# One order of work for a whole transformer layer, with transposes by DMA

## The diff under test

All streams now go into one call of `run`, and conditions (`when`) hold back what must not start yet. The scheduler picks per engine by rank among what is ready now, and only then across engines by time. Twelve x tiles of the first norm, all 16 of the second, and the transposes of rotated q and k, of attention's output, of the mLSTM output and of k for the backward states go through `dma_start_transpose` on the SP queue; the modulation of those norms is then applied in place. SiLU of the convolution becomes v(1 + tanh v) with v half the convolution's value (the convolution's weights are halved): half of the pieces get the product on VectorE, half on GpSimd. The masks move from GpSimd to VectorE; the gate of the mLSTM output is applied on GpSimd and its scaling on ScalarE, in place of one pass on VectorE. The backward states get a chain of their own. The up projections of the first 8 column blocks are loaded and computed for groups 4, 3 and 2 one by one while the mLSTM goes down through the tiles, and their weights are loaded four times in place of once. x is loaded for the residual straight into its place, and the mixer's activation is done in place.

```diff
+    def dmat(self, out, in_, reads=(), writes=(), dur=2.5, issue=1.15):
...
+
+        self.ops[q].append((waits, fn, (key, 16)))
+        self._commit(tok, reads, writes)
+        t0 = max(self.efree[q], est + 0.06)
+        self.efree[q] = t0 + issue
...
-            best = None
+            cand = {}
             for s in live:
                 t = self.start_of(s[2])
                 if t is None:
                     continue
-                c = (t + s[0] + s[2].rank, s[3])
-                if best is None or c < best[0]:
-                    best = (c, s)
+                e = s[2].eng
+                late = t > self.efree[e] + SOON
+                c = (late, t + s[0] + s[2].rank if late else s[0] + s[2].rank, s[3])
+                if e not in cand or c < cand[e][0]:
+                    cand[e] = (c, t, s)
+            best = min((((t, c[2]), s) for (c, t, s) in cand.values()), key=lambda x: x[0]) if cand else None
...
+    def norm_dma(t):
+
+        si = NCT + t
+        yield Req("sp", when=lambda: si in xn_of)
+        yield Req("sp", [xn_of[si]])
+        kb.dmat(hxT[:, :, t * 128:(t + 1) * 128], xnof[xn_of[si]][:], reads=[xn_of[si]], writes=[("hxr", t)], dur=3.6, issue=2.3)
+        R_xnb.give(xn_of[si])
+
+    def norm_scale(t0, n):
+        hr = [("hxr", t0 + i) for i in range(n)]
+        w = 128 * n
+        for c in range(KC):
+            yield Req("dve", hr + [("scsh", 0), ("scsh", 1)])
+            d_ = hxT[:, c, t0 * 128:t0 * 128 + w]
+            kb.op("dve", lambda e, c=c, d_=d_: e.tensor_scalar(d_, d_, scsh[:, 0, c:c + 1], scsh[:, 1, c:c + 1], ALU.mult, ALU.add),
+                  reads=hr + [("scsh", 0), ("scsh", 1)], writes=[("hxT", t0 + i, c) for i in range(n)], dur=0.17 + w / 3800.0)
...
-        kb.op("act", lambda e: e.activation(dst, ac[:, 0:m], AF.Silu), reads=[ak], writes=[dk], dur=t_act(m, 0, False))
+        tk = R_cth.take()
+        th = bufof[tk]
+        kb.op("act", lambda e: e.activation(th[:, 0:m], ac[:, 0:m], AF.Tanh), reads=[ak], writes=[tk], dur=t_act(m, 0, False))
+        if (j + g) % 2:
+            yield Req("pool", [tk])
+            kb.op("pool", lambda e: e.tensor_tensor(th[:, 0:m], th[:, 0:m], ac[:, 0:m], ALU.mult), reads=[tk, ak], writes=[tk], dur=0.2 + m * 2.1e-3)
+            kb.op("pool", lambda e: e.tensor_tensor(dst, th[:, 0:m], ac[:, 0:m], ALU.add), reads=[tk, ak], writes=[dk], dur=0.2 + m * 2.1e-3)
+        else:
+            yield Req("dve", [tk])
+            kb.op("dve", lambda e: e.scalar_tensor_tensor(dst, th[:, 0:m], 1.0, ac[:, 0:m], ALU.add, ALU.mult), reads=[tk, ak], writes=[dk], dur=t_stt(m))
         R_acc.give(ak)
+        R_cth.give(tk)
...
-    kb.run(sig)
...
+        yield Req("pe", [("kaT", kblk), qk_], banks=2, rings=[R_pT], when=lambda: prog["slot"] == n and xs_done() and T <= PACE * work[0] / WORK + 1)
...
-            yield Req("pool", [pk])
-            kb.op("pool", lambda e: e.tensor_tensor(
+            yield Req("dve", [pk])
+            kb.op("dve", lambda e: e.tensor_tensor(
                 bufof[pk][:].rearrange("p a (g t) -> p (a g) t", g=4), bufof[pk][:].rearrange("p a (g t) -> p (a g) t", g=4),
                 mneg[:, mi, :].unsqueeze(1).to_broadcast([128, 8, 128]), ALU.mult),
-                reads=[pk, ("mneg", mi)], writes=[pk], dur=2.2)
+                reads=[pk, ("mneg", mi)], writes=[pk], dur=0.75)
...
-        yield Req("pe", [yk], banks=1)
-        bt_ = kb.take()
-        transposes(yt, [yk], 4, bt_)
+        yield Req("sp", [yk])
+        kb.dmat(ya[T][:], yt[:], reads=[yk], writes=["ya%d" % T])
         R_yat.give(yk)
...
-    st = [(0.0, load_wout()), (0.0, scale_wout(range(4))), (-0.2, chain()), (-0.1, chain_vw()), (-0.1, chain_kt()), (0.0, slot_lane()), (0.0, slot_lane()), (0.0, slot_lane()), (-0.1, lane(range(0, NT, 2), attn_fin)), (-0.1, lane(range(1, NT, 2), attn_fin)),
+    st = sig + [(0.0, ones()), (0.0, more_pT()), (0.0, load_wout()), (-0.2, chain()), (-0.1, chain_vw()), (-0.1, chain_kt()), (0.0, slot_lane()), (0.0, slot_lane()), (0.0, slot_lane()), (-0.1, lane(range(0, NT, 2), attn_fin)), (-0.1, lane(range(1, NT, 2), attn_fin)),
           (0.0, lane(range(NTT), proj_v)), (0.0, lane(range(NT), proj_o))]
-    kb.run(st)
...
+    def m_ready():
+        return prog["chain"] == len(CH) and ("o", NT - 1) in pdone and ("o", NT - 2) in pdone
...
+    def back_kt():
+        for T in range(NT - 1, 0, -1):
+            yield Req("sp", rings=[R_ktb], when=m_ready)
+            yield Req("sp", qkeys("kT", T), rings=[R_ktb])
+            kk = R_ktb.take()
+            for h in range(4):
+                kb.dmat(bufof[kk][:, h:h + 1, :], kT[:, h, T * 128:(T + 1) * 128], reads=qkeys("kT", T), writes=[(kk, h)], dur=2.2, issue=0.35)
+            kk_of[T] = kk
+
+    def back_chain():
+
+        for T in range(NT - 1, 0, -1):
+            yield from back_step(T)
...
+    def back_step(T):
+        ti = T + NCT
+        yield Req("pe", banks=2, when=lambda: T in vb_of and T in kk_of)
+        kk = kk_of[T]
+        vb = vb_of[T]
+        kkeys = [(kk, h) for h in range(4)]
+        yield Req("pe", kkeys + [vb], banks=2)
+        b2 = state_mm(ti, 1, kk, vb, kkeys)
+        R_ktb.give(kk)
...
+        yield from state_add(ti, 1, b2, "pool")
+        yield Req("act", [("Cst", 1)], rings=[R_cb])
+        ck = R_cb.take()
+        kb.op("act", lambda e: e.copy(bufof[ck][:], Cst[:, 1, :, :]), reads=[("Cst", 1)], writes=[ck], dur=0.62)
+        cb_of[T - 1] = ck
...
+        yield Req("pool", HK + ["og%d" % T])
+        h2 = hs[:].rearrange("p h d -> p (h d)")
+        kb.op("pool", lambda e: e.tensor_tensor(h2, h2, og[T][:], ALU.mult), reads=HK + ["og%d" % T], writes=HK, dur=1.3)
...
-        yield Req("dve", [("fsm", fi, 3)])
+        yield Req("act", [("fsm", fi, 3)], rings=[R_yt])
+        yk = R_yt.take()
         for h in range(4):
-            kb.op("dve", lambda e, h=h, fi=fi, yk=yk: e.scalar_tensor_tensor(bufof[yk][:, h * 128:(h + 1) * 128], hs[:, h, :], fsm[:, fi, 3, h:h + 1],
-                                                                            og[T][:, h * 128:(h + 1) * 128], ALU.mult, ALU.mult),
-                  reads=[(hsk, h), ("fsm", fi, 3), "og%d" % T], writes=[(yk, h)], dur=0.3)
+            kb.op("act", lambda e, h=h, fi=fi, yk=yk: e.activation(bufof[yk][:, h * 128:(h + 1) * 128], hs[:, h, :], AF.Copy, scale=fsm[:, fi, 3, h:h + 1]),
+                  reads=[(hsk, h), ("fsm", fi, 3)], writes=[(yk, h)], dur=0.34)
         R_hs.give(hsk)
...
+        yield Req("sp", [(yk, h) for h in range(4)], rings=[R_ym])
         mk = R_ym.take()
-        transposes(bufof[yk], [(yk, h) for h in range(4)], 4, b)
+        kb.dmat(bufof[mk][:], bufof[yk][:], reads=[(yk, h) for h in range(4)], writes=[mk])
         R_yt.give(yk)
...
     def out_tile(T):
-        yield Req("pe", WOK + ["ya%d" % T], banks=2, when=lambda: T in ym_of and all(k in kb.made for k in WOK))
-        b = kb.take(2)
+        yield Req("pe", WOK + ["ya%d" % T], banks=1, when=lambda: T in ym_of and all(k in kb.made for k in WOK) and prog["fin"] == NT)
+        yield Req("pe", WOK + ["ya%d" % T, ym_of[T]], banks=1)
         mk = ym_of[T]
...
+    def norm2_dma(T):
+        si = NTT + T
+        yield Req("sp", when=lambda: si in xn2_of)
+        yield Req("sp", [xn2_of[si]])
+        kb.dmat(hxT[:, :, T * 128:(T + 1) * 128], bufof[xn2_of[si]][:], reads=[xn2_of[si]], writes=HX(T), dur=3.6, issue=2.3)
+        R_xn.give(xn2_of[si])
+        kb.made.add(("T2", T))
 
...
+    st += [(0.0, more_m()), (0.0, load_xb()), (-0.5, scale_wout(range(0, KC, 2), "dve")), (-0.5, scale_wout(range(1, KC, 2), "pool"))]
+    st += [(-0.2, back_vw()), (-0.2, back_kt()), (-0.3, back_chain())]
...
-    kb.run(st)
...
+    NPRE = NGT
+    loads = [(c, [g]) for g in (4, 3, 2) for c in range(NPRE)] + [(c, [1, 0]) for c in range(NPRE)]
+    loads += [(c, list(range(NG))) for c in range(NPRE, NCG)]
+    up = [(n, g) for n, (c, gs) in enumerate(loads) if c < GROUPS[-1][0] for g in gs]
+    up += [(n, g) for g in range(NG) for n, (c, gs) in enumerate(loads) if c >= GROUPS[-1][0]]
+    upleft = {n: len(gs) for n, (c, gs) in enumerate(loads)}
+
     def load_up():
-        for c in range(NCG):
-            yield Req("pool", rings=[R_wub])
+        for n, (c, gs) in enumerate(loads):
+            yield Req("pool", rings=[R_wub], when=lambda: prog["fin"] == NT)
             w = R_wub.take()
             kb.dma("pool", bufof[w][:], wup_d[c], writes=[w], kbytes=1024)
...
+    def m_done():
+        return ("H2", 0) in kb.made
...
-    up = [(c, g) for c in range(GROUPS[-1][0]) for g in (range(NG) if c else range(NG - 1, -1, -1))]
-    up += [(c, g) for g in range(NG) for c in range(*GROUPS[-1])]
-    upleft = {c: NG for c in range(NCG)}
...
+    def late_lane(fn):
+        yield Req("pe", when=m_done)
+        yield from fn()
+
+    st += [(-0.5, load_up()), (-0.6, more_f()), (0.1, load_down()), (0.2, scale_down()), (-0.5, spread5()), (0.3, load_fn())]
+    for i in range(2):
```

(100 more changed lines are left out.)

431 lines of the change are left out of this document (216 added, 215 removed).

## The program it belongs to

```python
hx = modulate(rmsnorm(x, norm_mix[l]), sh_a, sc_a)
qm, km, vm, om, gates_x, qa, ka, va = project_tokens(hx, w_in[l], qk_conv_w[l], qk_conv_b[l], gate_b[l])
# q_m, k_m: silu(dwconv(qk)); gates: exp input gate, sigmoid forget gate
hm, _, _ = mlstm_bidirectional(qm, km, vm, gates_x, st_f, st_b, True)   # st_f, st_b from the context
y_m = mlstm_merge(hm, om, mlstm_norm[l])                                # norm per head, times sigmoid(om)
y_a = window_attention(apply_rope(qa, cos, sin) * attn_scale, apply_rope(ka, cos, sin), va,
                       ka_c, va_c, attn_sink[l])                        # |i-j| <= 128, all context keys, a sink
x = x + g_a * (jnp.concatenate([y_m, y_a], axis=-1) @ w_out[l])
x = x + g_f * conv_glu(modulate(rmsnorm(x, norm_ffn[l]), sh_f, sc_f),
                       w_up[l], ffn_conv_w[l], ffn_conv_b[l], w_down[l])
# conv_glu: a, val = split(h @ w_up); (gelu(dwconv(a)) * val) @ w_down
return rmsnorm(x, final_norm)
```

## Baseline

| what | us |
|---|---|
| time, median of 3 (1049.62 to 1053.1) | 1052.47 |
| profiled execution, its own time | 1048.59 |
| its span on the slowest core (cores 1031.8 to 1046.8) | 1046.8 |
| TensorE busy, matmuls | 858.4 (82%) |
| VectorE busy | 645.6 (62%) |
| ScalarE busy | 456.8 (44%) |
| GpSimd busy | 334.5 (32%) |
| attention masks on GpSimd, 30 of 2251 ns | 67.3 |
| convolution passes of the mixer on VectorE, one | 0.638 and 0.644 |
| product gelu(a) * val on VectorE, one | 0.577 |
| output store of a tile, issue to landing | 2.7 |

### Its profile

How to read it: one execution, slowest core, us unless ns; L and a number is a source line. 1 busy time by engine, 2 the same in 40 slices (tenths; PEclk the granted TensorE clock), 3 DMA queues, 4 the chain that set the end, 5 groups by cost and what they waited for, 6 DMA issues and landing times.

```text
span 1046.8 us, 18654 instructions; the slowest of 8 cores (1031.8 to 1046.8 us)
## 1 busy us (share of the span) xinstructions
PE 858.4 (82%) x5868; PEld 470.9 (45%) x5868; DVE 645.6 (62%) x1259; ACT 456.8 (44%) x764; POOL 334.5 (32%) x395
## 2 busy tenths in 40 slices
PE   0448975897978862787776999999999999999994
PEld 0325543453444432444443555445554555455551
DVE  0135643676666778878783665556665565667785
ACT  2257633666556532655685443114420243124442
POOL 2123543016456574555552421003210122011111
PEclk9968998899989995888798999999999999999997
DMA  9963199690000024111126542014310233011122
GB/s 160 218 170 101 42 102 138 90 117 1 2 2 1 2 35 88 50 52 61 42 81 111 92 64 48 2 25 77 61 21 1 41 61 61 1 31 61 61 103 99
DMA packets 35741, 67.41 MB, mean 64 GB/s; under 512 B 3136, under 2 KB 19520, under 8 KB 35136
## 3 DMA queue, kind: packets, MB, share of 16 engines
q0 software_dynamic: 27008, 37.79, 24.3%
q1 hardware_dynamic: 8640, 28.43, 8.2%
HBM read 95.60 MB, written 8.39 MB: 99 GB/s over the span
## 4 chain that ended last, share of the span: by engine, by line
PE 61%; DVE 11%; DMA 11%; issue 8%; ACT 4%; POOL 4%; DVEq 0%; POOLq 0%; ACTq 0%; SPq 0%
PE pp L687 40%; PE pp L1613 15%; DMA wada<-w_ada 3%; DMA adst<-w_ada 3%; DMA xbuf<-x 2%; DVE acc L863 1%; DVE yt L1373 1%; ACT pT L1155 1%; PE pp L1150 1%; DVE Cst L1075 1%; PE pp L1179 1%; DMA wout<-w_out 1%; DVE Cst L1081 1%; DVE hsum L1358 1%; DVE acc L867 1%
## 5 line engine op out<-in xcount | busy, mean ns | idle before, releaser
L687 PE MATMUL pp<-hxT,wub 128*128 128x410 bf16 (+3 forms) x1760 | 310.2, 338 | 3.1 <-DMA wub<-w_up 3.1
L687 PEld LDWEIGHTS pp<-hxT,wub 128*128 128x128 bf16 x1760 | 171.9, 98 | 140.1 <-issue 5.5
L1613 PE MATMUL pp<-wdb,gT 128*128 128x512 bf16 x704 | 157.4, 384 | 6.1 <-DVE gT L1576 6.0
L1551 ACT ACTIVATE fac<-pp,ffcw 128x410 f32<-128x410 f32 (+1 forms) x110 | 76.2, 692 | 175.8 <-PE pp L687 175.8
L1618 DVE TENSOR_TENSOR x<-pp,x 128x512 f32<-128x512 f32 x128 | 88.6, 692 | 86.8 <-PE pp L1613 86.7
L1573 ACT ACTIVATE fth<-fac 128x410 f32<-128x410 f32 (+1 forms) x110 | 59.5, 541 | 120.9 <-DVE fac L1566 120.9
L1613 PEld LDWEIGHTS pp<-wdb,gT 128*128 128x128 bf16 x704 | 69.4, 99 | 90.5 <-issue 10.7
L1576 DVE TENSOR_TENSOR gT<-fth,pp 128x410 bf16<-128x410 f32 (+1 forms) x110 | 62.8, 577 | 60.6 <-PE pp L687 53.0
L1155 ACT ACTIVATE pT<-pp 128x1024 bf16<-128x1024 f32 x78 | 75.4, 1030 | 53.2 <-PE pp L1150 52.0
L209 POOL DMA_DIRECT2D wub<-w_up x22 | 12.4, 563 | 219.1 <-PE pp L687 215.9
L1160 POOL TENSOR_TENSOR pT<-pT,mneg 128x1024 bf16<-128x1024 bf16 x30 | 67.3, 2251 | 42.4 <-ACT pT L1155 42.3
(11 more groups left out here) (168 smaller groups left out, 1314.3 us busy)
## 6 DMA issues: line engine op xcount, KB each, us to landing
wub<-w_up POOLq DMA_DIRECT2D x22, 512.0 KB, 5.2
xbuf<-x SPq DMA_DIRECT2D x16, 512.0 KB, 5.5
adst<-w_ada POOLq DMA_DIRECT2D x16, 512.0 KB, 11.1
xb<-x SPq DMA_DIRECT2D x16, 512.0 KB, 3.5
out<-x SPq DMA_DIRECT2D x16, 512.0 KB, 2.7
wdb<-w_down POOLq DMA_DIRECT2D x22, 256.0 KB, 5.1
wada<-w_ada POOLq DMA_DIRECT2D x8, 512.0 KB, 21.8
wq<-w_qk POOLq DMA_DIRECT2D x8, 256.0 KB, 16.0
```

Source lines behind the costliest of these rows:

```text
L687: ins = e.matmul(ps1(b)[:, c0:c0 + n], lhs(k), rhs(k), start=(k == 0), stop=(k == KC - 1))
L1551: kb.op("act", lambda e: e.activation(ac[:, 0:m], ps1(ba)[:, o0 - i0:o1 - i0], AF.Identity, bias=ffcw[:, c, 3:4], scale=ffcw[:, c, 1:2]), ...
L1613: ins = e.matmul(ps1(b), bufof[gk[i]][:, T * 128:(T + 1) * 128], bufof[ws[i]][:, half * 512:(half + 1) * 512], start=(i == 0), stop=(c == ...
```

## Forecast, written ahead of the run

It took TensorE's matmuls to bound the kernel from 571 us on, with no engine full ahead of that. From 1052.5 us it took 78 us (50, 18 and 10) to reach 974 us, range 915 to 1040 us.

## Measured

Run time stayed within half a per cent, up by 0.49%.

| kernel | us, median | ratio to before, 95% interval |
|---|---|---|
| before | 1052.05 | |
| after the change | 1056.76 | 1.0049 [1.0031, 1.0067] |

The change made the kernel 0.5% slower. 974 us had been forecast, with 915 to 1040 as the range.

The account below looks back on a forecast made before the run.

Parts of the forecast that it names:

- transposes by DMA: Transposes moved from TensorE to one in-order DMA queue: no time counted in the sum, as they lie mostly in TensorE's idle time.
- up projections pulled into the hollow: 366 to 576 us, TensorE idle for 86.7 us: 24 pieces of 16 matmuls, 67 us, three quarters hidden, -50 us.
- weights hidden: The chain of waits runs 23.4 us through a load of modulation weights; 18 us hidden beside other work, -18 us.
- interleaving and masks: Attention interleaved with the convolution lanes, and masks moved from GpSimd to VectorE: perhaps 10 us gained, an estimate.
- The mixer is bound by matmuls: From 571 us on: one piece of 75.14 us, 432 matmuls of 0.174 us; shorter only if work leaves it.
- VectorE as the tight engine of the stage: 366 to 576 us: VectorE would be busy for 176 of 210 us, fitting but tightly, with the mLSTM chain on it.
- The strongest way to the other side: 154 transposes on one DMA queue, 3 us per tile of attention and mLSTM: 96 us lost, about 1070 us; slower 0.13.

## Afterwards

### Why the prediction was wrong

The forecast was 974 us; the kernel took 1056.8 against 1052.1. Main cause of the missing gain: the transposes by DMA in the mLSTM stage, the stretch between the end of attention and the end of the second norm. With these alone put back on TensorE (k of the backward states, the mLSTM output, the second norm) and everything else of the change kept, the kernel takes 1022.2 us, a ratio of 0.9754 [0.9729, 0.978] to the kernel before, in place of 1.0049 [1.0031, 1.0067]: they cost 0.0295 x 1050 = 31 us. The stage took 211.6 us with them and 169.3 without.

Two steps of the prediction failed most. It put the transposes at nothing, since they would lie in TensorE's idle time; they cost 31 us. And it counted 50 us for up projections pulled ahead; they were worth 12 to 14. The whole sum, forecast against measured:

| term | forecast, us | measured, us |
|---|---|---|
| up projections pulled into the hollow | -50 | -12 to -14 |
| everything else (weights hidden -18, interleaving and masks -10) | -28 | -12 |
| transposes by DMA | 0 | +31 |
| sum | -78 | +5 |

The -12 us of everything else are the one execution with neither the stage's DMA transposes nor early pieces, 1033.8 us, against the 1045.8 us that the kernel before took beside it.

Point by point:

- **The mixer is bound by matmuls; only moving work out shortens it.** Right. Its long piece runs at the same 0.174 us per matmul, and the span behind the second norm fell from 482.6 to 451.1 us.
- **24 pieces of up projections, 67 us, pulled into the hollow, three quarters hidden: -50 us.** The term that was furthest off. Only 11 pieces, 176 matmuls, ran before the second norm was over. And they were not free of cost: with the stage's transposes on TensorE the kernel takes 1022.2 us with the early pieces and 1033.8 without, so they are worth 12 to 14 us; with the transposes by DMA 10 us (ratio 1.0148 without them, 1.0049 with). Why so few ran is shown in part. The token groups are worked from the last, 4, down, and a piece needs the second norm of all tiles of its group, so the first began at 474.5 us, 80 us into the stage. But group 4 was normed by 471 us, group 3 by 528 and group 2 by 544, and the third piece, whose weights had landed by 412 us, ran at 533.7 us all the same. Its place in TensorE's order had been fixed when the program was built, and it lay behind work that waited: from 490.4 to 505.4 us TensorE stood idle while inputs and weights of that piece were there. What else held the pieces back isn't settled. The forecast counted the idle time of the whole stage, and not the part of it that the pieces can use.
- **VectorE as the tight engine of the stage (176 of 210 us).** Wrong limit. It was busy for 130 us in that stretch; some 38% of the stage's chain of waits ran through issue and landing of transposes.
- **The wait for modulation weights, -18 us, and -10 us from interleaving attention.** Not seen in the front, the part ahead of the stage, where they were expected: attention ended at 393.9 us, after 387.9 before. The later modulation weights now begin to load at 74 us in place of 132, beside x; the last x load is issued at 125.8 in place of 107.8 us, and TensorE is busy for 24.7 us of the first 105 (46.6 before). With the stage's transposes on TensorE, holding these weights back until x is through brought the end of attention from 392.4 to 384.0 us, but the time only from 1022.2 to 1019.5 us, within the uncertainty, and the stage behind took 174.2 us in place of 169.3. The missing gain is thus explained in part, and the rest of it stays open. What gain there is lies behind: in the execution with neither DMA transposes of the stage nor early pieces the front was 6 us longer than before, the stage 15 us and the mixer 6 us shorter. Which part of the change did that wasn't tested.
- **The transposes taken from TensorE lie mostly in its idle time.** Right, and it counts against the change: put back, all of them keep TensorE busy for 30 us more (850.9 us in place of 821.1), and yet the kernel with all of them back takes 1021.7 us. They freed time that nothing was waiting for, at the price of a longer path for each tile.
- **The strongest way to the other side: 154 transposes on one in-order queue delay each tile by 3 us, 96 us in all.** The mechanism that decided, given too small a chance (0.13 for slower). For the 16 tiles of the mLSTM its size was near: 42.3 us went in the stage, 2.6 us each. For the 16 of attention it was wrong: with the transposes of the front put back too the kernel takes 1021.7 us, against 1022.2, so they cost nothing there.

The mechanism in the stage, as far as the runs show it: the mLSTM goes down through the tiles one after another, and each tile's output projection, second norm and next step hang on transposes. A k transpose of 128 x 128 occupied the queue for 1.1 to 1.25 us (the schedule had been made with an estimate of 0.35), four per tile, ahead of the tile's mLSTM output in the same queue, which then took 3.1 us to land; the second norm's took 4.3 us as the median and up to 13.5. In the kernel before a 128 x 128 transpose on TensorE lasted 0.23 to 0.26 us, and one copy of 0.6 us followed for four. The Trainium skill's page "VectorE: DVE Perf Modes", section "The three transpose paths", gives 390 ns for a 128 x 128 bf16 transpose on TensorE and 1309 ns by DMA. The trace has less than that figure on TensorE; by DMA the issue alone took 1.1 to 1.25 us, and a k tile had landed 3.0 us (median) after the start of its issue, more than twice the figure, which is what a waiting tile sees.

With k alone put back, some 8 us came back of the 31. The chain of waits says where the rest sits: in the changed kernel it passes 35 us through issue in the transposes' queue and 51 us through landings of the mLSTM output and the second norm; with k back on TensorE 3 us and 58 us. So what remains is mainly landing. No run puts back the mLSTM output or the second norm alone, and none keeps the DMA transposes in an order built on their measured times, so how the other 23 us divide between these isn't settled. Load on the DMA engines has a part, but is not the main cause: with all but two of the early pieces gone and each weight loaded once the stage still took 197.5 us with DMA transposes, against 161.7 with neither.

### What to carry to other kernels

A DMA transpose takes work from an engine and puts latency into a path: here 30 us of TensorE's work against landings of 2.2 to 13.5 us. In a serial chain over tiles, where issue and landing are waited for, that cost 31 us, even though all engines looked half idle; ahead of it, the other 62 transposes neither cost nor gained anything that shows in the time. And when work is pulled into idle time, count the idle time that lies after its inputs are ready, and ask where the fixed order of an engine puts it: here 24 planned pieces became 11, and 50 us became 12 to 14. An order fixed when the program is built can't step around a transfer that lands late; one landing of 13.5 us held TensorE for 15 us with other work ready.

### What the hardware showed unexpectedly

- The time to issue a DMA transpose on SP goes with the load. In the mLSTM stage it is mostly 1.1 to 1.25 us, whether for 128 x 128 or for a tile of 128 x 1024; in the front, with the DMA engines' share at 1.00 from 52 to 105 us, single issues took much longer, with plain loads behind them in the same queue (SP queue, start us, us, what). With 16 loads of weights held back until x was through, and with no other difference, the median of the first norm's twelve issues fell from 3.73 to 1.93 us.

```profile
73.72 6.87 SPq L241 DMA_TRANSPOSE hxT<-xnb  x1
80.64 2.49 SPq L210 DMA_DIRECT2D ropet<-rope  x1
83.22 4.43 SPq L241 DMA_TRANSPOSE ya<-qrb  x1
87.85 0.42 SPq L210 DMA_DIRECT2D xbuf<-ctx  x1
```

- The longest landings of the second norm's tiles, 13.5 us in the changed kernel, 22.1 with k back on TensorE and 16.9 with only two early pieces left (medians 4.3, 4.6 and 3.6), each began within 1.5 us of the issue of weight loads of 512 KB. That these loads alone made them so long isn't shown.
- The transposes come as small packets: 71,728 packets under 512 B in place of 3,136 (3,568 with every transpose back on TensorE). The hardware queue moved 44.64 MB in place of 28.43, and its share of the 16 engines' time rose from 8.2% to 19.6%. The Trainium skill's page "Advanced Engine Details and Errata", section "X-Bar Transpose (TRN2)", holds that such DMAs are as fast as regular ones. Here a tile of 256 KB, transposed within SBUF, took a median of 4.3 us to land in the mLSTM stage (`hxT<-xn`), while a plain load of 512 KB took 3.9 us (`x<-x`) in the same stage: slower for half the bytes. These are times to landing beside other transfers; no run here measures the bandwidth of either alone.
